# First weights as plain f32 pieces cast on chip, context tiles in fifth place, gate third of the modulation in head 0

**Profile.** The page is one execution under the profiler, slowest core; times in us unless marked ns, Lnnn a source line. Parts: engine busy times, 40 slices in busy tenths (PEclk is TensorE's granted clock), DMA queues, the critical chain, the costliest instruction groups (busy, mean ns, idle before and its releaser), DMA issues.

```text
span 682.4 us, 7518 instructions; the slowest of 8 cores (674.5 to 682.4 us)
## 1 busy us (share of the span) xinstructions
PE 507.6 (74%) x2498; PEld 241.1 (35%) x2498; DVE 474.0 (69%) x449; ACT 385.2 (56%) x382; POOL 72.1 (11%) x108
## 2 busy tenths in 40 slices
PE   1223999998947948957967866966966944999994
PEld 0122545543513513523523422422422411444441
DVE  1112799870589789589689689689689686476555
ACT  2214666437777777786785895795795760122111
POOL 3002133121100110000000000000000000010000
PEclk9996999999979978878877979879879885999998
DMA  8999973024232219313311412312200296167432
GB/s 148 184 208 257 203 177 32 0 39 45 18 30 22 50 17 153 56 16 30 56 15 17 69 16 27 59 15 28 50 1 0 81 226 188 53 225 215 155 116 100
DMA packets 55014, 57.98 MB, mean 85 GB/s; under 512 B 40128, under 2 KB 40128, under 8 KB 54976
## 3 DMA queue, kind: packets, MB, share of 16 engines
q0 software_dynamic: 43888, 22.29, 27.5%
q1 hardware_dynamic: 11088, 35.21, 15.2%
HBM read 67.71 MB, written 12.06 MB: 117 GB/s over the span
## 4 chain that ended last, share of the span: by engine, by line
PE 43%; DVE 19%; issue 12%; ACT 11%; DMA 11%; another core or an unknown queue 2%; DVEq 0%; ACTq 0%; POOL 0%; POOLq 0%
PE ps L786 14%; PE ps L742 13%; PE ps L721 7%; DVE xc L481 6%; DMA adaW<-ada_w 6%; DVE ti L494 5%; DMA xmT<-w_out 5%; PE ps L772 4%; ACT ti L368 3%; DVE ps L536 3%; ACT tr L368 2%; ACT sp L347 2%; PE ps L799 2%; DVE ti L500 2%
## 5 line engine op out<-in xcount | busy, mean ns | idle before, releaser
L742 PE MATMUL ps<-xmT,wr 128*128 128x512 bf16 x768 | 205.9, 427 | 45.6 <-DVE xc L481 38.8
L742 PEld LDWEIGHTS ps<-xmT,wr 128*128 128x128 bf16 x768 | 81.1, 107 | 160.2 <-issue 92.3
L481 DVE SCALAR_TENSOR_TENSOR xc<-ps,par,xc 128x770 f32<-128x770 f32 x72 | 72.8, 1019 | 21.0 <-ACT xc L322 15.6
L772 PE MATMUL ps<-xcb,wg 128*128 128x512 bf16 (+1 forms) x160 | 43.6, 372 | 46.1 <-DVE xcb L488 24.4
L368 ACT ACTIVATE tr<-ps,der 128x1024 f32<-128x1024 f32 (+1 forms) x48 | 41.1, 899 | 47.8 <-DVE ti L500 38.7
L731 PE MATMUL ps<-xmT,wr 128*128 128x388 bf16 x384 | 64.9, 327 | 0.0
L531 DVE TENSOR_TENSOR gub<-gub,sp 128x1024 f32<-128x1024 f32 x16 | 19.6, 1226 | 62.9 <-ACT sp L347 62.9
L786 PE MATMUL ps<-W,V 128*128 128x512 bf16 x256 | 59.3, 379 | 0.2 <-DVE tr L688 0.2
L240 POOL DMA_DIRECT2D wr<-w_in x32 | 28.2, 881 | 294.6 <-PE ps L742 247.1
L721 PE MATMUL ps<-W,xmT 128*128 128x512 bf16 x256 | 57.7, 384 | 1.1 <-DVE Bt L588 0.7
L786 PE MATMUL ps<-xmT 128*128 128x512 bf16 x160 | 41.9, 394 | 19.0 <-DMA xmT<-w_out 19.0
(11 more groups left out here) (90 smaller groups left out, 687.0 us busy)
## 6 DMA issues: line engine op xcount, KB each, us to landing
xin<-x SPq DMA_DIRECT2D x16, 512.0 KB, 11.6
wr<-w_in POOLq DMA_DIRECT2D x32, 256.0 KB, 4.5
out<-tr SPq DMA_DIRECT2D x16, 512.0 KB, 3.0
adaW<-ada_w POOLq DMA_DIRECT2D x3, 2048.0 KB, 36.4
gub<-x SPq DMA_DIRECT2D x8, 512.0 KB, 4.7
a<-x SPq DMA_DIRECT2D x8, 512.0 KB, 5.0
yspill<-ystg SPq DMA_DIRECT2D x6, 512.0 KB, 2.6
xmT<-yspill SPq DMA_DIRECT2D x5, 512.0 KB, 15.1
```

What stands on the lines that cost most here:

```text
L481: e.scalar_tensor_tensor(out=xcp, in0=src[:, :, tp:tp + 385], scalar=par[:, P_CW + h * 4 + tp:P_CW + h * 4 + tp + 1], in1=xcp, op0=ALU.mul ...
L742: m = e.matmul(pslice(c + b * 512, 512), lhsT=wr[:, slot * 1024 + k * 128:slot * 1024 + (k + 1) * 128], rhs=xmT[:, k * XP + o:k * XP + o + ...
L772: m = e.matmul(pslice(c + q0 - c0, q1 - q0), lhsT=wg2[:, wo:wo + 128], rhs=xcb[:, q0:q1], start=True, stop=True)
```

**Old kernel.**

| | before |
|---|---|
| time, median of 3 runs | 686.18 us (685.82 to 687.73) |
| profiled execution, span of its slowest core (core 1) | 682.4 us |
| spans of all cores | 674.5 to 682.4 us |
| PE / DVE / ACT / POOL busy in the span | 507.6 / 474.0 / 385.2 / 72.1 us |
| core 1, 80 to 100 us: PE / DVE / ACT busy | 19.29 / 18.54 / 13.74 us of 20 |
| core 1, 100 to 120 us: PE / DVE / ACT busy | 19.57 / 18.95 / 12.22 us of 20 |
| core 1, 180 to 200 us: PE / DVE / ACT busy | 14.46 / 16.99 / 18.75 us of 20 |
| a pair's transposes in the chain (L799, 16 matmuls) | 1.75 us |
| mean granted clock of PE, core 1 | 0.906 |

**Task.**

```python
m = silu(cond) @ ada_w + ada_b            # ada_w: 1024 x 3072 -> shift, scale, gate
h = rmsnorm(x, norm_g) * (1 + scale) + shift
z = h @ w_in                              # 1024 x 5120 -> xa, ga, u, v, gb (1024 each)
zc = h_ctx @ w_in[:, :1024]               # context tokens: xa alone, modulated by c_ctx
xc = depthwise_conv4(xa) ; r, i = sigmoid(per-head 128x128 products of xc), two directions
a = exp(-8 * r * softplus(-lam)) ; scan h = a*h + sqrt(1-a*a)*(i*xc), forward and backward,
    started from the final state of the context
vn = layernorm(gelu(v)) ; mixed = w_s(128x128, per group) @ vn (chunks of 128) + b_s
y = concat([y_lru * silu(ga), gelu(u) * mixed * silu(gb)])
x_new = x + gate * (y @ w_out)            # w_out: 2048 x 1024
out = rmsnorm(x_new, final_g)
```

**Modification.**

- ada_w's first two thirds come as 8 pieces of 1 MB (128 rows, 8 KB each), and w_in's v columns as 4 pieces of 1 MB, all plain f32 on SyncE's queue, into 4 staging slots that lie in V. ACT and DVE each cast half of every piece to bf16. The token tiles are put between them in the same queue. PE multiplies the modulation piece by piece (accumulating over k).
- The first v pair is made half by half, so that it can begin with half of W16.
- The context pair takes slot 4 of 9; the latent pairs move one slot ahead up to there. xa's first two parts and the conv of head 0 move one slot back.
- The gate third is loaded (GpSimd's queue, cast by DMA, 4 MB) into W16 after the last v product, multiplied between the xa products of head 1 in head 0, and gx is formed by DVE after head 0's mix.
- Exp and Ln of lambda, and the four small constants made of it, move from the beginning to the end of the first stage.

```diff
-            adaW = sb(s1, "adaW", 8 * 2048, BF16)
+            adab = sb(s1, "adab", 4 * 2048, BF16)
...
-            gv = adaW[:, 8192:16384].bitcast(F32)
+            gv = sb(s1, "gv", 4 * D, F32)
...
+        stg = [V[:, i * 4096:(i + 1) * 4096].bitcast(F32) for i in range(4)]
...
+        CSLOT = 4
+
+        def xpair(slot):
+            return slot if slot < CSLOT else slot - 1
...
+            if h == 0:
+                fill += [(role(h, 0), ("gx", 0, 0))]
...
+        def stage_in(e, j):
+            dst = stg[j % 4]
+            if j >= 4:
+                e.wait_ge(a_cast, j - 3)
+                e.wait_ge(v_cast, j - 3)
+            if j < 8:
+                e.dma_start(out=dst, in_=adaw_d[j * 128:(j + 1) * 128, 0:2 * D]).then_inc(d_stg[j % 4], 16)
+            else:
+                hf, kk = (j - 8) // 2, (j - 8) % 2
+                e.dma_start(out=k3(dst, 512), in_=winv[:, 4 * kk:4 * kk + 4, 3072 + hf * 512:3584 + hf * 512]).then_inc(d_stg[j % 4], 16)
...
+            stage_in(e, 0)
+            stage_in(e, 1)
+            stage_in(e, 2)
             e.dma_start(out=par[:, P_ADAB:P_ADAB + 24], in_=adabT_d[:, :]).then_inc(d_modpar, 16)
             e.dma_start(out=par[:, P_NG:P_NG + 8], in_=ngT_d[:, :]).then_inc(d_modpar, 16)
...
+            tile_in(e, 0)
+            stage_in(e, 3)
+            stage_in(e, 4)
+            tile_in(e, 1)
+            for j in range(5, 10):
+                stage_in(e, j)
+            tile_in(e, 2)
+            stage_in(e, 10)
+            tile_in(e, 3)
+            stage_in(e, 11)
+            tile_in(e, 4)
+            tile_in(e, 5)
...
         def pool_program(e):
-            for sl in range(2):
-                e.dma_start(out=k3(adaW[:], 2048)[:, :, sl * 1024:(sl + 1) * 1024], in_=adawv[:, :, sl * 1024:(sl + 1) * 1024]).then_inc(d_ada[sl], 16)
-            e.dma_start(out=k3(W16[:], 1024), in_=winv[:, :, 3072:4096]).then_inc(d_wv, 16)
-            load_slice(e, 0, 0, d_rx)
...
             pool_vrs(e, 15)
+            e.wait_ge(p_v, 16)
+            e.dma_start(out=k3(W16[:], 1024), in_=adawv[:, :, 2048:3072]).then_inc(d_adg, 16)
...
+        def act_cast(e, k):
+            e.wait_ge(d_stg[k % 4], 16 * (k // 4 + 1))
+            if k >= 4:
+                e.wait_ge(p_mk, k - 3)
+            e.activation(out=adab[:, (k % 4) * 2048 + D:(k % 4 + 1) * 2048], in_=stg[k % 4][:, D:2 * D], func=AF.Identity).then_inc(a_cast)
...
+        def dve_wcast(e, hf, kk):
+            j = 8 + 2 * hf + kk
+            e.wait_ge(d_stg[j % 4], 16 * (j // 4 + 1))
+            e.tensor_copy(out=k3(W16[:], 1024)[:, 4 * kk:4 * kk + 4, hf * 512:(hf + 1) * 512], in_=k3(stg[j % 4], 512)).then_inc(v_cast)
...
+                if h == 0:
+                    e.wait_ge(p_gx, 1)
+                    e.wait_ge(d_bg, 16)
+                    e.tensor_tensor(out=gxt, in0=pslice(fpair("gx", 0, 0), 1024), in1=bgrep, op=ALU.add).then_inc(v_gx)
                 dve_w(e, s)
                 dve_w(e, s + 1)
...
+            for k in range(8):
+                if k == 7:
+                    pe_tr(e, 0)
+                i = pe_mod(e, k)
+                if k < 7:
+                    i.then_inc(p_mk)
             i.then_inc(p_mod)
...
+                    if s_ == 0:
+                        pe_v(e, 0, 0)
+                        pe_v(e, 1, 0)
+                        pe_v(e, 0, 1).then_inc(p_v)
+                        pe_v(e, 1, 1).then_inc(p_v)
...
                     pe_xa(e, h + 1, 0)
                     pe_xa(e, h + 1, 1)
+                    if h == 0:
+                        pe_gx(e)
                     pe_xa(e, h + 1, 2)
```

More of the change, by code:

```diff
@@ L107, in build_nc @@
         ident = ystg[:, 0:256].bitcast(F32)
+        identb = ystg[:, 704:832]
         ones_b = ystg[:, 256:384]
@@ L126, in build_nc @@
         d_xin = [sem("d_xin%d" % i) for i in range(6)]
-        d_ada = [sem("d_ada%d" % i) for i in range(3)]
-        d_wv, d_ws, d_rx, d_ru, d_rgb, d_rga = [sem(n) for n in ("d_wv", "d_ws", "d_rx", "d_ru", "d_rgb", "d_rga")]
+        d_stg = [sem("d_stg%d" % i) for i in range(4)]
+        d_adg, d_ws, d_rx, d_ru, d_rgb, d_rga = [sem(n) for n in ("d_adg", "d_ws", "d_rx", "d_ru", "d_rgb", "d_rga")]
         d_wg = [sem("d_wg%d" % i) for i in range(2)]
@@ L135, in build_nc @@
         d_out = [sem("d_out%d" % i) for i in range(4)]
[L136 to L141, removed]
+        g_idz, g_idf, g_ident, g_ones, g_negh, g_pad, g_rstd, g_vrs, g_ors = [sem(n) for n in (
+            "g_idz", "g_idf", "g_ident", "g_ones", "g_negh", "g_pad", "g_rstd", "g_vrs", "g_ors")]
@@ new lines, in build_nc @@
+        a_cs, a_cast, a_e1, a_sp, a_ssq, a_xm, a_gv, a_tap, a_u, a_gb, a_ga, a_gate, a_a, a_a2, a_sq, a_osq = [sem(n) for n in (
+            "a_cs", "a_cast", "a_e1", "a_sp", "a_ssq", "a_xm", "a_gv", "a_tap", "a_u", "a_gb", "a_ga", "a_gate", "a_a", "a_a2", "a_sq", "a_osq")]
+        v_cst, v_csb, v_cast, v_mod, v_gm, v_ms, v_xs, v_xm, v_gx, v_bt, v_bst, v_mv, v_ve, v_vh = [sem(n) for n in (
+            "v_cst", "v_csb", "v_cast", "v_mod", "v_gm", "v_ms", "v_xs", "v_xm", "v_gx", "v_bt", "v_bst", "v_mv", "v_ve", "v_vh")]
@@ L147, in build_nc @@
         GPIECES = ((0, 1024), (1024, 2048), (2048, NV))
+        CSLOT = 4
+        def xpair(slot):
+            return slot if slot < CSLOT else slot - 1
         fill = []
         nf = 0
-        for g in range(1, 9):
-            more = {3: [("bt", 0, 0)], 4: [("xa", 0, 0)], 6: [("xa", 0, 1)], 8: [("xa", 0, 2), ("gx", 0, 0)]}.get(g, [])
-            for x in [("v", 2 * g - 2, 0), ("v", 2 * g - 1, 0)] + more:
+        for s_ in range(9):
+            mine = [] if s_ == CSLOT else [("v", 2 * xpair(s_), 0), ("v", 2 * xpair(s_) + 1, 0)]
+            mine += {2: [("bt", 0, 0)], 5: [("xa", 0, 0)], 7: [("xa", 0, 1)], 8: [("xa", 0, 2)]}.get(s_, [])
+            for x in mine:
@@ L186, in sync_program, with tile_in @@
+        def tile_in(e, t):
+            b6 = t % 6
+            if t // 2 == CSLOT:
+                src = ctx_d[(t % 2) * 128:(t % 2 + 1) * 128, :]
+            else:
+                n = 2 * xpair(t // 2) + t % 2
+                src = x_d[n * 128:(n + 1) * 128, :]
+            if t >= 6:
+                e.wait_ge(v_xs, t - 5)
+            e.dma_start(out=xin[:, b6 * D:(b6 + 1) * D], in_=src).then_inc(d_xin[b6], 16)
         def sync_program(e):
             e.dma_start(out=par[:, P_CT:P_CT + 16], in_=cT_d[:, :]).then_inc(d_ct, 16)
+            stage_in(e, 0)
+            stage_in(e, 1)
+            stage_in(e, 2)
@@ L208, in sync_program @@
+            for t in range(6, 18):
+                tile_in(e, t)
+            e.wait_ge(v_vh, 16)
+            e.dma_start(out=bgrep, in_=bgrep_d[:, :]).then_inc(d_bg, 16)
             e.wait_ge(v_gx, 1)
@@ L260, in pool_program @@
             e.wait_ge(g_negh, 1)
-            for t in range(6):
+            for t in range(4):
                 pool_rstd(e, t)
+            e.wait_ge(a_cast, 10)
+            e.wait_ge(v_cast, 10)
             e.dma_start(out=wsTb[:], in_=wsT_d[:, :]).then_inc(d_ws, 16)
[L264 to L268, removed]
+            load_slice(e, 0, 0, d_rx)
+            for s_ in range(9):
+                if s_ >= 1 and s_ - 1 != CSLOT:
+                    pool_vrs(e, 2 * xpair(s_ - 1) + 1)
+                if s_ <= 6:
+                    pool_rstd(e, 2 * s_ + 4)
+                    pool_rstd(e, 2 * s_ + 5)
+                if s_ != CSLOT:
+                    pool_vrs(e, 2 * xpair(s_))
+                if s_ == 1:
+                    load_slice(e, 1, 2048, d_ru)
+                if s_ == 3:
                     load_wg(e, 0)
                     load_wg(e, 1)
-                if g == 5:
+                if s_ == 5:
+                    load_slice(e, 3, 1024, d_rga)
                     load_slice(e, 2, 4096, d_rgb)
[L273 to L279, removed]
             pool_vrs(e, 15)
+            e.wait_ge(p_v, 16)
+            e.dma_start(out=k3(W16[:], 1024), in_=adawv[:, :, 2048:3072]).then_inc(d_adg, 16)
             e.wait_ge(p_xa, 3)
@@ L342, in act_gb @@
             e.wait_ge(p_gb, 2 * h + i + 1)
-            if h == 0 and i == 0:
-                e.wait_ge(v_gx, 1)
-            else:
+            if h > 0 or i > 0:
                 e.wait_ge(v_gg, 2 * h + i)
@@ L350, in act_ga @@
             e.wait_ge(p_ga, 2 * h + i + 1)
+            if h == 1 and i == 0:
+                e.wait_ge(p_gx, 1)
             if h >= 2 and i == 0:
@@ L367, in act_gate @@
                 e.wait_ge(v_y, h - 1)
+            if gate == 1 and q == 0 and h == 1:
+                e.wait_ge(d_gxs, 16)
             e.activation(out=dst[:, c0:c1], in_=pslice(fpair("g", h, j), c1 - c0), func=AF.Tanh, scale=0.5,
@@ L414, in act_program @@
             e.activation(out=csbf, in_=par[:, P_CT:P_CT + 16], func=AF.Silu).then_inc(a_cs)
-            for t in range(4):
-                act_sq(e, t)
+            for k in range(3):
+                act_cast(e, k)
+            act_sq(e, 0)
+            act_cast(e, 3)
+            act_cast(e, 4)
```

(192 more changed lines are left out.)

89 lines of the change are left out of this document (33 added, 56 removed).

**Forecast.** It took waiting for weights to bound the kernel until 67.5 us, then PE, with DVE close behind. 686.2 - 21 + 4.3 + 1.5 + 3 was given as 674, put at 672 us for the next conv's slack, range 665 to 679.

**Outcome.** Run time went up by 0.98%.

The changed kernel takes 693.46 us (median of 4, 692.56 to 694.26), the kernel before 686.12 us beside it: ratio 1.0098, 95% interval 1.0081 to 1.0115. It is slower by about 7 us, where 14 us less was forecast. Every ratio in this document is taken against the kernel before on the same chip, and leaves out executions in which the cores of one die ran over 1% longer than the other's at a lower granted clock.

A forecast was written before the change was run, and what follows sets the result against it.

The forecast's parts named there:

- head 0 begin some 17 us earlier: Beginning of head 0: some 17 us left of the 21 us gained at the first v pair.
- Plain f32 on SyncE's queue reaches about 320 GB/s: Weight loads: 14.7 MB takes 46 us at 320 GB/s; W16 complete near 49 us, cast near 51.
- The first half of the v products runs while the rest lands, so the first pair ends at 54 us: First stage: modulation there near 36 us, first pair ends at about 54 instead of 75.4 us, 21 us gained.
- Behind the first pair PE does the same work, plus 1.75 us and a bubble of 2 us for the context pair: Rest of first stage: 1.75 + 6.91 us a pair, plus these and about 2.5 us waiting for fifth and sixth tiles.
- The gate third leaves the path at the end of the stage (3.45 us); Exp and Ln cost 1.5 us: Before head 0: PE saves the gate third's 3.45 us; Exp, Ln and their table loads add about 1.5 us.
- its 4.3: Term of the sum 686.2 - 21 + 4.3 + 1.5 + 3, for the changes behind the first v pair.
- some slack: The next conv's slack, for which the forecast was put at 672 us instead of the sum's 674.
- Head 0 loses about 3 us to the gate product: Head 0: gate product stands behind two xa products; DVE must wait and add gx, about 3 us lost.
- Later heads are unchanged: Heads after head 0, and the output stage: no change in time.
- The strongest way to the other side: Loads and head 0: plain f32 at most about 250 GB/s, other losses, ending at 688 us; slower had chance 0.03.
- waits for casts: Part of the 688 us case: staging slots wait for casts in the first stage, 7 us more.
- late tokens: Part of the 688 us case: token tiles come late behind the weights, 5 us.

**Why the prediction was wrong.**

It forecast 672 us; 693.46 us were measured, against 686.12 us of before. The forecast had head 0 begin some 17 us earlier; it began 1.7 us later (median of the eight cores). Two things failed there: the first v pair didn't end as early as forecast, and the context pair in mid-stage cost more than PE's time for it. With everything but the faster loads and the lambda constants' new place put back, the kernel gains 4.4 us, and this is all that the loads were worth.

**Main cause.** The earlier start of the v products was given back inside the first stage, because the context pair had been moved into the middle of it. There PE stands idle for DVE: 10.7 us lie between two v products, where 1.75 us are usual. In front the pair still delays the first v product by 5.9 us (median), but from there to head 0 it saves about 11 us. With the context pair alone put back, head 0 begins at 144.5 us instead of 149.8 and the kernel takes 684.02 us (on another chip); with the bias product bt, xa and the conv of head 0 put back too, it takes 0.9993 of before instead of 1.0098. That is about 7 us, of which about 5.5 us are seen at the beginning of head 0.

**Second cause.** The gate third in head 0. With it put back as well, the kernel runs at 0.9936 of before, 679.56 us: another 4 us. DVE waits and adds for 2.95 us in head 0, but with the context pair in front the whole head takes 54.1 us with the gate third in it and 53.9 us without (medians). What shows is in heads 1 to 6: in the three profiles with the gate third in the first stage the slowest core takes 310.5 to 311.5 us for them, in the five with it in head 0 316.5 to 318.8 us, at a lower granted clock of PE.

The steps, one by one:

- *Plain f32 on SyncE's queue reaches about 320 GB/s.* Right: 312 GB/s. W16, the v columns of w_in, was forecast to land at 49 us and landed at 53.7. The queue starts slowly (0.41 MB in the first 6 us, 242 GB/s over the first 20 us, 323 behind), and 15.7 MB moved until then instead of 14.7.
- *The first half of the v products runs while the rest lands, so the first pair ends at 54 us.* Wrong, by 12 us, the largest miss of the sum: it ended at 66.4, 9 us earlier than before instead of 21. PE's program has the second pair's transposes ahead of the first v product, and these wait for token tile 3 (counted from 0), which lands at 55 us, behind the weights. The order of the program had to be read, not only the semaphores of the v products. With the transposes moved behind, the first pair ended at 56 us, but tokens held the second pair's products until 64 us, and only 1.7 us remained at the beginning of head 0. A start is worth what the second item can follow.
- *Behind the first pair PE does the same work, plus 1.75 us and a bubble of 2 us for the context pair.* This is the step that turned a gain into a loss. From the end of the first pair to the start of the last xa product it took 76.7 us instead of 65.8 on the slowest cores. The context pair makes 9.0 us of the difference instead of 3.75: 5.6 us idle for DVE, which was busy for 5.39 us of them (and for 19.16 of the 20 us from 80 to 100 us), transposes at a granted clock of 0.57 behind it (3.3 us for 1.75), and its own transposes. The other 1.8 us are longer waits for DVE at Bt (1.34 us instead of 0.71) and at the conv (1.70 instead of 0.43). The warning was in the profile: DVE 18.95 of 20 us busy beside PE's 19.57. I named it, and then counted only PE's time and a bubble of 2 us.
- *The gate third leaves the path at the end of the stage (3.45 us); Exp and Ln cost 1.5 us.* Mis-sized: the conv and cast of head 0 ran on DVE beside the gate product and don't wait for it; only the first gates do. ACT had done Exp and Ln at 148.8 us, but the constants made of them stand behind the cast in DVE's program, so ACT waited 4.28 us and began head 0 at 153.1 us instead of 151.1. The sum also holds the 1.5 us twice, once in its 4.3 and once more beside it: its own terms give 672.5 us, not 674. So the 672 that was forecast agrees with them only by chance, since it was reached from 674 by a guess at some slack.
- *Head 0 loses about 3 us to the gate product.* Right for DVE, with 1.73 + 1.22 us. The whole head's median rose by 2.5 us in the changed kernel, and by 1.75 us between the two slowest cores; with the context pair in front it rose by only 0.1 us.
- *Later heads are unchanged.* Wrong: their instructions are, their time is not. Three cores need 317.9 us for heads 1 to 6 instead of at most 310.5, and in the slow heads PE spends more time at its lower level, behind stretches where it waits for ACT. Which of the two brings the other was not tested.
- *The strongest way to the other side: 250 GB/s, waits for casts, late tokens and 8 us lost in head 0, for 688 us.* Its rate would have added 13 us by itself (14.7 MB at 250 instead of 320 GB/s), so its terms come to more than 688. Of these the late tokens came true, at tile 3; the rate was 312 GB/s and head 0 lost 2.5 us. That the measured time lies near its end is luck: it has neither the context pair nor the later heads in it.

On the slowest cores the losses add up: 1.9 us at head 0's cast, 1.75 in head 0, 7.6 in heads 1 to 6, less 2.1 us behind, are the 9.2 us between the spans of 682.4 and 691.6 us. So on that core most of the slowdown lies in the heads; the first stage lost what was to be its gain.

What stays open: why cores go into the slow pattern when the gate third is in head 0. With its product cut from 16 to 2 matmuls, seven of eight cores stayed out, and one needed 318.8 us. Whether the 4 MB load, the addition or only the shift in time of the rest brings the pattern wasn't separated. With the gate third alone put back, and the context pair still in the middle, no core was in the pattern (307.5 to 311.5 us for heads 1 to 6); but the time of that run (698.10 us) can't be used, because six cores of its profile ran at an even clock of 0.81 in the first stage and head 0. Its two cores at the full clock began head 0 at 149.2 and 149.4 us, against a median of 144.0 with the context pair in front as well, so the pair's place costs the first stage about as much without the gate third in head 0; what it then costs in time is open.

**What to carry to other kernels.**

Side work that stands in front of a stage, where the engines wait for data, can be much cheaper there than in the middle of it (here 5.9 against about 11 us): before moving it, add its time to the busiest engine of the place it goes to, which need not be the one that leads the chain. Before counting on an earlier start, follow every engine's program in its order up to the first item, and then to the second. A change that was forecast as one gain is better timed in its parts: here the loads gained 4.4 us, and the two things moved along with them cost 11 us.

**What the runs showed of the hardware.**

- An idle stretch of 5.6 us on PE is paid twice: on core 6 of the changed kernel the 16 transposes behind it ran at a granted clock of 0.57 and took 3.3 us instead of 1.75.
- A head with the same instructions takes 51.2 us at a mean granted clock of 0.90 and 54.6 us at 0.81, and cores of one execution differ in this for several heads on end. With eight cores the slowest decides: in the profile of the kernel with the gate product cut to 2 matmuls seven cores had spans of 667.9 to 673.5 us and one 683.5, and that execution took 685.1 us.
- With all 8 cores loading at once, the plain f32 queue of core 6 moved 17.61 MB in the first 60 us, 312 GB/s over the 94.1% of them in which it was busy.
